# A hybrid decoder layer on one core: split first weight load, bias added by VectorE, router products between output products

## The chip, the core and the metric

The kernel runs on one core of one Trainium2 chip. The metric is the device time of one execution in microseconds. Before the change three runs took 784.14 to 785.39 us, median 784.73.

## What is computed

One layer of a decoder over 256 tokens of width 1024, all in float32:

```python
xn = rms_norm(x, norm_mix_g)
proj = xn @ w_in                      # 1024 x 5120: r, k, v | q, k, v | two gates
y_r = rwkv7_branch(...)               # 8 heads x 64, delta-rule state, three LoRA products
y_m = moba_branch(q, k, v, ...)       # 8 heads x 64, causal softmax
                                      #   logits = q @ k.T + rel_table[t5_bucket(k_pos - q_pos)]
h = sigmoid(gate_r) * (y_r @ w_br_rwkv) + sigmoid(gate_m) * (y_m @ w_br_moba)
x = x + h @ w_out
x = x + hier_moe(rms_norm(x))         # 32 experts, 2 per token: w_gate, w_up, w_down
```

The relative bias depends on k_pos - q_pos and the head only, so that one row of 383 values for each head (`NV`) holds all of it, and the 128 x 256 tile of a head is that row, moved by one for each query.

## The kernel before

The program writes each engine's queue out by hand; every queue runs in order, and semaphores join them. Names that end in `_in` are loads.

*Weights of the first part.* Fourteen chunks of 2 MB pass through ring slots 0 and 1: ten of w_in (`pre_load(c)`, c = 0 to 9), the two branch matrices (10, 11) and the two halves of w_out (12, 13). A chunk is used as two halves g = 2c and 2c + 1. For each half ScalarE writes a rounded copy (`pre_hi(g)`, tile `wh`) and VectorE the remainder (`pre_lo(g)`, tile `wl`), both in three buffers (`NB`); the activations are split in the same way (`xh`, `xl`; `hh`, `hl`). PE makes three products of each pair, 48 matmuls a half in `project(g)`, which counts `half`. `pre_load(c)` waits until both remainders of chunk c - 2 are written (`freed`, count `lo_d`). So SyncE's queue is: x, all constants (`cst`, 808 KB, with identity, head blocks and masks), three small vectors, chunks 0 to 10, then a wait for `y` (the end of the recurrence), expert loads 0 to 2, chunks 11 to 13, and the other expert loads.

*Start.* ScalarE sums the squares of x, waits for the constants, takes the root; VectorE scales x; PE transposes it; VectorE multiplies by the gain (`xnT`), ScalarE rounds (`xh`, four pieces), VectorE subtracts (`xl`, four pieces). After that come `pre_hi(0)` to `(2)` and `pre_lo(0)` and `(1)`. VectorE then makes `xd_` and the three token-shift mixtures `XM` (24 instructions, `xmix`), sets `ES` (an operand with two ones for each head), folds the masks and copies `BT`; only then `pre_lo(2)` and `(3)`. PE's queue is project(0), the bias row (line 1439), 32 small matmuls on `ES` (line 1444), project(1), `lora_in()`, project(2), project(3), `lora_out()`, project(4) and so on to project(11), with the recurrence's small products in between.

*Relative bias.* `bias_rows` is a DRAM tensor of 8 rows. ScalarE's queue stores the rows (line 530) and reads them back skewed, each partition one element on, as `HK` (line 546); `JJ`, the reversed identity, is loaded over the mask `C_M0T` (line 545). For each head, `scores(h)` multiplies `JJ` by `HK` into the bank and adds q times k to it: four matmuls. VectorE's `hmax(h)` takes the maxima of the bank, ScalarE's `exps(h)` the exponentials, `hnorm(h)` divides, PE transposes (`turn`) and multiplies by v (`values`). Heads 0 to 4 stand between the five levels L of the triangular inversion (`level_mask`, `grow`, lines 1572 to 1587), heads 5 to 7 between the state products.

*Output and router.* project(12) to (19) are the gates, g = 20 to 23 the branch products, g = 24 to 27 the products with w_out (`out_half`). VectorE's `mix(g)` joins the branches, `h_lo` writes their remainders. `turn_x2(j)` transposes the new x, `logits(j)` multiplies it by the router's weights. While VectorE chooses experts (`cum`), PE runs `keep_warm(13)`, matmuls whose result nobody reads.

*Experts.* 96 loads of 2.097 MB (gate, up, down for each of 32 experts) go through ten slots. Loads 0 to 9 go out as slots of the first part come free, 7 to 9 after the last `half`; load 10 waits for the first `gate_up`, and each later one for the product that read its slot.

## Time and profile before

| | |
|---|---|
| median of three runs | 784.73 us |
| the profiled execution | 785.57 us, span on the core 783.7 us |
| busy share of the span | PE 79%, VectorE 33%, ScalarE 23%, GpSimd 5% |
| moved | 238.7 MB, 305 GB/s over the span |
| chain that ended last | DMA 44%, PE 43%, VectorE 6% |
| largest line of PE before the experts | 1353 (the split products), 17% of the chain |

The chain is followed backwards from the last instruction, so that its shares name what the end waited for, where busy shares do not. The shares of busy time mix two stages that differ: the part up to the experts, and the experts.

### The profile page before, as it was taken

Reading aid. Unit: us, or ns where it says so; the run is one execution under the profiler, and the core shown is the slowest. Engines: PE = TensorE matmul, PEld = TensorE weight load, DVE = VectorE, ACT = ScalarE, POOL = GpSimd, SP = SyncE. Lnnn points to the kernel's source line nnn. Section 1 sums busy time; section 2 is a strip of 40 time slices with the busy share of each in tenths; the row PEclk is TensorE's granted clock in tenths of the full one; section 3 lists DMA queues with packets and bytes.
Section 4 is the critical chain, followed back from the end, with each engine's and each line's share of the span. In section 5 each row is a group of like instructions: output and inputs, shape, how many; then the busy total and the mean of one; then the engine's idle time right before and its main releaser. Section 6 shows DMA issues by size and latency. Waiting matters only on the chain.

```text
span 783.7 us, 16099 instructions
## 1 busy us (share of the span) xinstructions
PE 615.9 (79%) x7372; PEld 468.3 (60%) x7372; DVE 259.4 (33%) x476; ACT 178.8 (23%) x304; POOL 35.6 (5%) x61
## 2 busy tenths in 40 slices
PE   2499999999999989999886677667667767646655
PEld 1488998788789989867453444344434434423333
DVE  3854896774348583342311001001001000100101
ACT  3434854523336434411000000000000000000000
POOL 3000000000000400000000000000000000000000
PEclk9989999999999999999898879888978887988897
DMA  9634350120026978879999999999999999999992
GB/s 287 217 109 165 108 191 26 37 75 3 4 108 275 370 282 318 322 282 427 420 427 426 421 427 425 423 427 427 422 424 426 424 424 428 422 425 427 423 413 99
DMA packets 35905, 238.73 MB, mean 305 GB/s; under 512 B 2636, under 2 KB 4908, under 8 KB 19452
## 3 DMA queue, kind: packets, MB, share of 16 engines
q1 hardware_dynamic: 33000, 233.62, 73.1%
q10 hardware_dynamic: 1860, 2.72, 1.0%
q0 software_dynamic: 976, 1.33, 0.7%
q8 instruction: 59, 0.97, 0.5%
q14 instruction: 10, 0.08, 0.0%
HBM read 236.61 MB, written 1.06 MB: 303 GB/s over the span
## 4 chain that ended last, share of the span: by engine, by line
DMA 44%; PE 43%; DVE 6%; issue 3%; SPq 2%; ACT 1%; DVEq 0%
DMA ring<-in_w_up_dram 20%; PE bank L1353 17%; DMA ring<-in_w_gate_dram 9%; PE bank L1831 8%; DMA reg<-in_w_gate_dram 5%; DMA reg<-in_w_up_dram 5%; DMA ring<-in_w_in_dram 2%; DMA ring<-in_w_out_dram 2%; PE bank L1823 2%; SPq L391 2%; PE bank L1857 2%; PE bank L1572 1%; PE bank L1587 1%; DVE ring L824 1%; PE bank L1586 1%
## 5 line engine op out<-in xcount | busy, mean ns | idle before, releaser
L1831 PE MATMUL bank<-ring,reg 128*32 128x256 f32 x1248 | 133.2, 491 | 63.0 <-issue 28.5
L1831 PEld LDWEIGHTS bank<-ring,reg 128*32 128x32 f32 x1248 | 69.6, 140 | 101.8 <-issue 90.7
L1353 PE MATMUL bank<-xs,wh 128*128 128x256 f32 x640 | 120.2, 290 | 9.8 <-DVE wl L295 9.8
L1353 PEld LDWEIGHTS bank<-xs,wh 128*128 128x128 f32 x640 | 102.3, 196 | 12.0 <-DVE wl L295 10.1
L1239 DVE TENSOR_TENSOR slab<-bank,reg 64x256 f32<-64x256 f32 x32 | 13.7, 428 | 282.4 <-ACT reg L747 282.4
L1353 PE MATMUL bank<-xs,wl 128*128 128x256 f32 x320 | 91.7, 286 | 0.0
L1831 PE MATMUL bank<-slab,reg 128*32 128x256 f32 x576 | 61.5, 498 | 30.8 <-DMA slab<-in_w_up_dram 11.6
L747 ACT ACTIVATE reg<-bank 64x256 f32<-64x256 f32 x32 | 12.0, 376 | 294.7 <-PE bank L1831 294.7
L295 DVE TENSOR_TENSOR wl<-ring,wh 128x2048 fp32r<-128x2048 f32 x28 | 63.8, 2288 | 28.0 <-ACT wh L290 27.6
L1353 PEld LDWEIGHTS bank<-xs,wl 128*128 128x128 f32 x320 | 62.7, 196 | 0.0
L1831 PEld LDWEIGHTS bank<-slab,reg 128*32 128x32 f32 x576 | 32.1, 142 | 50.6 <-issue 46.3
L290 ACT ACTIVATE wh<-ring 128x2048 fp32r<-128x2048 f32 x28 | 53.2, 1908 | 20.6 <-DMA ring<-in_w_br_rwkv_dram 5.9
L1831 PE MATMUL bank<-reg 128*32 128x256 f32 x224 | 37.1, 505 | 15.2 <-DMA ring<-in_w_up_dram 9.7
L1857 PE MATMUL bank<-ring,slab 128*32 128x256 f32 x640 | 40.4, 393 | 7.5 <-issue 7.0
L1249 DVE COPY slab<-bank 128x256 f32<-128x256 f32 x32 | 13.6, 424 | 92.5 <-PE bank L1857 92.5
L470 POOL TENSOR_TENSOR reg<-slab 128x256 f32<-128x256 f32 x32 | 19.7, 616 | 420.9 <-PE bank L1838 400.1
L1866 PE MATMUL bank<-slab,reg 32*128 32x256 f32 x512 | 36.4, 399 | 0.5 <-DVE slab L1249 0.5
L1857 PEld LDWEIGHTS bank<-ring,slab 128*32 128x32 f32 x640 | 22.9, 112 | 18.0 <-issue 11.0
L1831 PEld LDWEIGHTS bank<-reg 128*32 128x32 f32 x224 | 17.4, 144 | 25.3 <-issue 23.5
L1353 PE MATMUL bank<-wh,xs 128*128 128x256 f32 x128 | 25.2, 296 | 2.8 <-DVE xs L1124 2.8
L1866 PEld LDWEIGHTS bank<-slab,reg 32*128 32x128 f32 x512 | 23.2, 184 | 6.8 <-issue 5.0
L1353 PEld LDWEIGHTS bank<-wh,xs 128*128 128x128 f32 x128 | 21.4, 203 | 3.0 <-DVE xs L1124 3.0
(328 smaller groups left out, 854.2 us busy)
## 6 DMA issues: line engine op xcount, KB each, us to landing
ring<-in_w_up_dram SPq DMA_DIRECT2D x20, 2048.0 KB, 39.1
ring<-in_w_down_dram SPq DMA_DIRECT2D x20, 2048.0 KB, 41.5
ring<-in_w_gate_dram SPq DMA_DIRECT2D x19, 2048.0 KB, 42.0
ring<-in_w_in_dram SPq DMA_DIRECT2D x10, 2048.0 KB, 7.8
slab<-in_w_up_dram SPq DMA_DIRECT2D x9, 2048.0 KB, 38.1
slab<-in_w_down_dram SPq DMA_DIRECT2D x9, 2048.0 KB, 41.8
slab<-in_w_gate_dram SPq DMA_DIRECT2D x9, 2048.0 KB, 42.4
reg<-in_w_gate_dram SPq DMA_DIRECT2D x4, 2048.0 KB, 42.6
```

The lines of the kernel that those rows point to most:

```text
L290: eng.activation(part_view(wh, b, kind), half_view(slot, kind, j), ACT.Copy).then_inc(s["hi"], 1)
L295: eng.tensor_tensor(part_view(wl, b, kind), half_view(slot, kind, j), part_view(wh, b, kind).bitcast(F32), ALU.subtract).then_inc(s["lo_d" ...
L391: sp.dma_start(dst, src).then_inc(slot_in[ORDER[idx % NR]], 16)
L470: pool.tensor_tensor(gmat, bcast(sel_[:, :, e], 2, 4), bcast(bcast(gsel[:, :, e], 2, S), 2, 4), ALU.mult).then_inc(s["gmat"], 1)
L747: act.activation(sg, gu_bank[b][0:64, 0:256], ACT.Silu).then_inc(s["sil"], 1)
L1239: dve.tensor_tensor(hb, gu_bank[b][64:128, 0:256], sg, ALU.mult).then_inc(s["h"], 1)
L1249: dve.tensor_copy(ysb[b], y_bank[b][:, 0:256]).then_inc(s["ysb"], 1)
L1353: ins = pe.matmul(bank_ap, stat[a], mov[b], start=(first and i == 0 and fresh), stop=(last and i == 2), skip_group_check=True)
L1823: ins = pe.matmul(acc[n % 4][:, 0:S * (hi - lo)], rows_, sel_all[:, a, S * lo:S * hi], start=(a == 0), stop=(a == 1))
L1831: ins = pe.matmul(gu_bank[b][32 * j:32 * j + 32, 0:256], xt[k], w[:, k, 256 * (j % 2):256 * (j % 2) + 256], start=(k == 0), stop=(k == KD ...
L1857: ins = pe.matmul(y_bank[b][32 * j:32 * j + 32, 0:256], hTs[:, k, h, :], w[:, h, k, 256 * j:256 * j + 256], start=(h == 0 and k == 0), sto ...
L1866: ins = pe.matmul(acc[j][:, 256 * a:256 * a + 256], wTs[b][32 * j:32 * j + 32, P * a:P * a + P], ysb[b][32 * j:32 * j + 32, :], start=(fir ...
```

## The change

It has four parts.

1. The constants are loaded in three pieces: identity and head blocks, and the two epsilons, ahead; the masks and the rest (`consts2`) after chunk 0. Chunk 0 is loaded as two halves of its columns, the first with a semaphore of its own, `w_first`. GpSimd's lora loads wait for `w_first`. ScalarE makes `wh` 0 and 1 ahead of the pieces of `xh` and issues its own lora loads after them. VectorE sets `ES` and makes `wl` 0 ahead of `xnT`, `wl` 1 and 2 ahead of the mixtures. The vectors are transposed after project(0), and `lora_in()` moves behind project(2). 
2. `bias_rows` becomes 128 copies of the eight rows, written in one store from 8 partitions (1.57 MB; ScalarE's queue, g = 0). The read back at g = 7 takes copy p for partition p with a skew that makes `JJ` needless. `scores(h)` keeps two matmuls; `hmax(h)` adds `HK` and writes the sum to `PR`, from which maxima and exponentials are taken.
3. SyncE sends chunks 1 to 8, waits for `y`, sends expert loads 0 to 2, then chunks 9 to 13. `pre_lo(25)` stands behind `h_lo(1)` and no longer ahead of it.
4. `logits(0)` and `turn_x2(2)` stand ahead of and inside the last product; `keep_warm` has 11 matmuls and not 13.

```diff
--- before.py
+++ after.py
...
 sem_names = (
-    "consts gain vecs vecs2 lora_w lora2 biasc xre "
+    "consts consts2 w_first gain vecs vecs2 lora_w lora2 biasc xre "
...
-bias_rows = nc.dram_tensor("bias_rows", [H, 384], F32).ap()
+bias_rows = nc.dram_tensor("bias_rows", [P, H, 384], F32).ap()
...
 AR = R(O_AR, CT, 2, T)
+TAB = R(O_YM, NV, p1=H)
...
 pads = [A(8208 + i * CT * (T + 1), CT, T + 1) for i in range(3)]
-JJ = cst[:, C_M0T:C_M0T + P]
...
     c = g // 2
-    split_hi(eng, g, g % NB, c % 2, pre_kind(c), g % 2, lambda: eng.wait_ge(pre_in[c % 2], 16 * (c // 2 + 1)))
+    split_hi(eng, g, g % NB, c % 2, pre_kind(c), g % 2,
+             lambda: eng.wait_ge(s["w_first"], 16) if g == 0 else eng.wait_ge(pre_in[c % 2], 16 * (c // 2 + 1)))
...
         sp.dma_start(xin[:, a, :], x[0, P * a:P * a + P, :]).then_inc(x_in[a], 16)
-    sp.dma_start(cst, consts[:, :]).then_inc(s["consts"], 16)
+    sp.dma_start(cst[:, 0:C_MK], consts[:, 0:C_MK]).then_inc(s["consts"], 16)
+    sp.dma_start(cst[:, C_EPS:NCONST], consts[:, C_EPS:NCONST]).then_inc(s["consts"], 16)
+    first = w_in[0].rearrange("(k p) n -> p k n", p=P)[:, :, PCH[0]:PCH[0] + 512]
+    sp.dma_start(half_view(0, "cols", 0), first[:, :, 0:256]).then_inc(s["w_first"], 16)
+    sp.dma_start(half_view(0, "cols", 1), first[:, :, 256:512]).then_inc(pre_in[0], 16)
+    sp.dma_start(cst[:, C_MK:C_EPS], consts[:, C_MK:C_EPS]).then_inc(s["consts2"], 16)
...
-    for c in range(11):
+    for c in range(1, 9):
...
         load(idx)
-    for c in range(11, PRE):
+    for c in range(9, PRE):
...
     pool.dma_start(R(O_G + 768, 8, p1=32), rel_bias[:, :]).then_inc(s["biasc"], 16)
+    pool.wait_ge(s["w_first"], 16)
...
         act.wait_ge(s["rms0"], a + 1)
-    act.wait_ge(s["consts"], 16)
+    act.wait_ge(s["consts"], 32)
     act.activation(st_[:, 4:6], st_[:, 0:2], ACT.Sqrt, scale=1.0 / D, bias=eps).then_inc(s["rms0"], 1)
+    pre_hi(act, 0)
+    pre_hi(act, 1)
+    for q in range(4):
+        act.wait_ge(s["xnT"], 2 * q + 2)
+        act.activation(xh[:, 2 * q:2 * q + 2], xnT[:, 2 * q:2 * q + 2, 1:T + 1], ACT.Copy).then_inc(s["xhi"], 1)
...
     act.dma_start(R(O_YR + CW, CW), g2[0]).then_inc(s["lora2"], 16)
-    for q in range(4):
-        act.wait_ge(s["xnT"], 2 * q + 2)
-        act.activation(xh[:, 2 * q:2 * q + 2], xnT[:, 2 * q:2 * q + 2, 1:T + 1], ACT.Copy).then_inc(s["xhi"], 1)
-    for g in range(NB):
-        pre_hi(act, g)
+    pre_hi(act, 2)
...
         act.activation(lt[:, 1, :], banks[2][:, T:2 * T], ACT.Sigmoid).then_inc(s["lt"], 1)
-        act.wait_ge(s["vec"], 1)
-        act.dma_start(bias_rows[:, 0:NV], R(O_B, NV, p1=H)).then_inc(s["vecst"], 16)
...
                            bias=VT[:, V_W0 + ct:V_W0 + ct + 1]).then_inc(s["sgm"], 1)
-        act.wait_ge(s["vecst"], 16)
...
             act.activation(gg[:, 2 * i:2 * i + 2, :], two(1 + i), ACT.Copy).then_inc(s["gout"], 1)
-        act.wait_ge(s["xlo"], 4)
-        act.wait_ge(s["mfold"], 1)
-        act.dma_start(JJ, bias_consts[:, 768:896]).then_inc(s["hank"], 16)
-        act.dma_start(HK, bass.AP(bias_rows.tensor, 0, [[1, P], [384, H], [1, 2 * P]])).then_inc(s["hank"], 16)
...
         pre_hi(act, g + NB)
-        if g == 1:
+        if g == 0:
+            act.wait_ge(s["vec"], 1)
+            act.dma_start(bias_rows[:, :, 0:NV].rearrange("p h n -> h p n"), bcast(TAB, 1, P)).then_inc(s["vecst"], 16)
+        elif g == 2:
             lora_hidden()
+        elif g == 7:
+            act.wait_ge(s["vecst"], 16)
+            act.wait_ge(s["xmix"], 3)
+            act.dma_start(HK, bass.AP(bias_rows.tensor, P - 1, [[H * 384 - 1, P], [384, H], [1, 2 * P]]))\
+               .then_inc(s["hank"], 16)
...
         for q, (lo, hi) in enumerate(((0, 256), (256, 384))):
-            act.activation(PR[:, h % 3, lo:hi], banks[6 + h % 2][:, lo:hi], ACT.Exp, bias=mx[:, h, q:q + 1],
+            act.activation(PR[:, h % 3, lo:hi], PR[:, h % 3, lo:hi], ACT.Exp, bias=mx[:, h, q:q + 1],
...
+    dve.wait_ge(s["consts"], 32)
+    link(dve.memset(ES, 0.0))
+    dve.tensor_copy(ES.rearrange("p (c n) -> p c n", c=CT)[:, :, 0:2], bcast(bones[:, HD - 1:HD + 1], 1, CT)).then_inc(s["bt"], 1)
+    pre_lo(dve, 0)
...
     xl_part(3)
+    pre_lo(dve, 1)
+    pre_lo(dve, 2)
...
     flink(dve.tensor_copy(VT, banks[1][:, 0:NVEC]), "PT", 1)
-    pre_lo(dve, 0)
-    pre_lo(dve, 1)
+    dve.wait_ge(s["vecmm"], 1)
+    dve.tensor_tensor(TAB, banks[0][0:H, 0:NV], R(O_G + 384, NV, p1=H), ALU.add).then_inc(s["vec"], 1)
+    dve.wait_ge(s["bt"], 2)
+    dve.tensor_copy(BT.rearrange("p c n -> p (c n)"), banks[3][:, :]).then_inc(s["bt"], 1)
...
     link(dve.tensor_scalar(gqk[:, 0:1], VT[:, V_QG:V_QG + 1], HD ** -0.5, None, ALU.mult))
-    link(dve.memset(ES, 0.0))
-    dve.tensor_copy(ES.rearrange("p (c n) -> p c n", c=CT)[:, :, 0:2], bcast(bones[:, HD - 1:HD + 1], 1, CT)).then_inc(s["bt"], 1)
...
         link(dve.memset(p_[:, :, 0:1], 0.0))
+    dve.wait_ge(s["consts2"], 16)
...
     link(dve.tensor_tensor(causal[:, C:P], causal[:, 0:C], id64, ALU.add))
-    dve.wait_ge(s["bt"], 2)
-    dve.tensor_copy(BT.rearrange("p c n -> p (c n)"), banks[3][:, :]).then_inc(s["bt"], 1)
-    dve.wait_ge(s["vecmm"], 1)
-    dve.tensor_tensor(R(O_B, NV, p1=H), banks[0][0:H, 0:NV], R(O_G + 384, NV, p1=H), ALU.add).then_inc(s["vec"], 1)
-    for g in range(2, 4):
-        pre_lo(dve, g)
+    pre_lo(dve, 3)
...
         dve.wait_ge(s["score"], h + 1)
-        bk_ = banks[6 + h % 2]
-        dve.reduce_max(mx[:, h, 0:1], bk_[:, 0:256], AX.X)
-        link(dve.reduce_max(mx[:, h, 1:2], bk_[:, 256:384], AX.X))
+        bk_, pr_ = banks[6 + h % 2], PR[:, h % 3]
+        if h == 0:
+            dve.wait_ge(s["hank"], 16)
+        if h >= 3:
+            dve.wait_ge(s["pT"], h - 2)
+        dve.tensor_tensor(pr_[:, 0:256], bk_[:, 0:256], HK[:, h, :], ALU.add)
+        link(dve.tensor_tensor(pr_[:, 256:384], bk_[:, 256:384], HK[:, h, P:2 * P], ALU.add))
+        dve.reduce_max(mx[:, h, 0:1], pr_[:, 0:256], AX.X)
+        link(dve.reduce_max(mx[:, h, 1:2], pr_[:, 256:384], AX.X))
...
     mix(22)
-    pre_lo(dve, 25)
...
     h_lo(1, 0, 4)
+    pre_lo(dve, 25)
...
-    pe.wait_ge(s["consts"], 16)
+    pe.wait_ge(s["consts"], 32)
...
         ins.then_inc(s["xT"], 1)
-    pe.wait_ge(s["vecs"], 16 * 6)
-    pe.wait_ge(s["vecs2"], 16 * 7)
-    pe.transpose(banks[1][:, 0:NVEC], R(O_K, P, p1=NVEC), ident[0:NVEC, 0:NVEC]).then_inc(s["vecT"], 1)
...
         if g == 0:
+            pe.wait_ge(s["vecs"], 16 * 6)
+            pe.wait_ge(s["vecs2"], 16 * 7)
+            pe.transpose(banks[1][:, 0:NVEC], R(O_K, P, p1=NVEC), ident[0:NVEC, 0:NVEC]).then_inc(s["vecT"], 1)
...
             ins.then_inc(s["bt"], 1)
-        elif g == 1:
+        elif g == 2:
...
             pe.wait_ge(s["qkn"], 2)
-            pe.wait_ge(s["hank"], 32)
...
         bk_ = banks[6 + h % 2]
-        pe.matmul(bk_[:, 0:256], JJ, HK[:, h, :], start=True, stop=False)
-        pe.matmul(bk_[:, 0:256], qb[hp, ct, P:T], kb[hp, ct, :], start=False, stop=True)
-        pe.matmul(bk_[:, 256:384], JJ, HK[:, h, P:2 * P], start=True, stop=False)
-        pe.matmul(bk_[:, 256:384], qb[hp, ct, 0:P], kb[hp, ct, 0:P], start=False, stop=True)\
+        pe.matmul(bk_[:, 0:256], qb[hp, ct, P:T], kb[hp, ct, :], start=True, stop=True)
+        pe.matmul(bk_[:, 256:384], qb[hp, ct, 0:P], kb[hp, ct, 0:P], start=True, stop=True)\
...
     turn_x2(0)
-    for g in (26, 27):
-        ready(g)
-        pe.wait_ge(s["x2"], g - 25)
-        for a in range(TT):
-            ins = out_half(g, a, range(KD))
-        ins.then_inc(s["half"], 1)
-        turn_x2(g - 25)
+    ready(26)
+    pe.wait_ge(s["x2"], 1)
+    for a in range(TT):
+        ins = out_half(26, a, range(KD))
+    ins.then_inc(s["half"], 1)
+    turn_x2(1)
     pe.wait_ge(s["wrg"], 1)
-    for j in range(3):
-        logits(j)
+    logits(0)
+    ready(27)
+    out_half(27, 0, range(KD))
+    turn_x2(2)
+    out_half(27, 1, range(KD)).then_inc(s["half"], 1)
+    logits(1)
+    logits(2)
...
-    keep_warm(13)
+    keep_warm(11)
...
```

## Rows read from the trace of the kernel before

**Rows 1.** Page, part 2: busy tenths in 40 slices of 19.6 us, DMA engines.
```profile
DMA  9634350120026978879999999999999999999992
```

**Rows 2.** Windows: stretch, length; busy (count) of PE, PEld, DVE, ACT, POOL; PEclk, DMA, GB/s.
```profile
56.10:118.80 62.70, 62.70 (x545) 58.25 (x547) 46.91 (x72) 38.24 (x53) 0.00 (x0) 1.00 0.44 153
...
333.40:338.10 4.70, 4.17 (x70) 2.77 (x69) 2.24 (x11) 1.65 (x2) 0.61 (x1) 1.00 0.00 0
...
338.10:764.90 426.80, 302.79 (x3616) 186.83 (x3616) 52.07 (x129) 30.18 (x82) 19.11 (x31) 0.86 1.00 422
```

**Rows 3.** Chain; timeline of SyncE; page, part 6 (count, KB, us to landing).
```profile
263.34 16.10 DMA ring<-in_w_out_dram
...
338.12 0.33 SPq L391 DMA_DIRECT2D ring<-in_w_up_dram  x1
...
ring<-in_w_in_dram SPq DMA_DIRECT2D x10, 2048.0 KB, 7.8
```

**Rows 4.** Timeline: start, us, line [idle before <-releaser]; last row: chain.
```profile
8.71 1.28 ACT L490 ACT_TABLE_LOAD   x1 [1.68 <-DMA reg<-in_consts_dram]
...
21.25 3.71 ACT L290 ACTIVATE wh<-ring 128x2048 fp32r<-128x2048 f32 x2 [2.84 <-DMA ring<-in_w_in_dram]
...
26.57 1.91 ACT L290 ACTIVATE wh<-ring 128x2048 fp32r<-128x2048 f32 x1 [1.61 <-DMA ring<-in_w_in_dram]
...
25.61 0.79 PE L1353 MATMUL bank<-xs,wh 128*128 128x256 f32 x2 [9.81 <-DVE wl L295]
...
27.68 2.28 DVE L821 TENSOR_TENSOR ring<-reg 128x2048 f32<-128x2048 f32 x1
...
30.00 9.59 DVE L824 SCALAR_TENSOR_TENSOR ring<-ring,reg 128x256 f32<-128x256 f32 x24
...
40.18 1.94 PE L1444 MATMUL bank<-reg,ring 128*32 128x128 f32 x32 [5.79 <-DVE ring L830]
...
67.62 0.41 PE bank L1397
```

**Rows 5.** Chain, one VectorE addition, VectorE's windows (busy, count, PEclk, DMA, GB/s), attention.
```profile
151.33 0.63 PE bank L1490 x2
...
152.59 0.42 PE bank L1492 x2
...
187.92 0.43 PE bank L1490 x2
...
204.32 0.42 DVE L1028 TENSOR_TENSOR ring<-bank,reg 128x256 f32<-128x256 f32 x1 [1.11 <-PE bank L1670]
...
144.68:153.42 8.74, 8.51 (x15) 1.00 0.01 2
...
163.16:172.89 9.73, 5.18 (x12) 1.00 0.01 3
```

**Rows 6.** Timeline (DVE, PE), windows and chain around g = 24.
```profile
281.42 2.29 DVE L295 TENSOR_TENSOR wl<-ring,wh 128x2048 fp32r<-128x2048 f32 x1 [2.27 <-ACT wh L290]
...
286.28 2.28 DVE L295 TENSOR_TENSOR wl<-ring,wh 128x2048 fp32r<-128x2048 f32 x1
...
289.76 0.58 PE L1353 MATMUL bank<-wh,xs 128*128 128x256 f32 x1 [2.83 <-DVE xs L1124]
...
289.80:292.00 2.20, 2.20 (x10) 2.20 (x11) 2.13 (x4) 0.63 (x1) 0.00 (x0) 0.50 1.02 432
...
289.76 13.23 PE bank L1353 x96
```

**Rows 7.** Chain, warm-up matmuls, and timeline, DVE, the row that makes cum.
```profile
321.36 6.96 PE bank L1798 x26
...
326.56 0.23 DVE L1190 TENSOR_TENSOR slab<-slab 128x64 f32<-128x64 f32 x1
```

**Rows 8.** ScalarE's DMA queue, 70 to 84 us and 56 to 60: packets, MB, share.
```profile
q10 hardware_dynamic: 1184, 1.11, 26.0%
...
q10 hardware_dynamic: 16, 0.01, 1.7%
```

## The prediction, on record before the changed kernel ran

> **What bounds the kernel now.** I read the slices of the page first. The DMA row is uneven up to about 335 us (slice 17) and stands at 8 and 9 from there to the end [rows 1]. So there are two regimes, and the windows by stage say what each is: from 56.1 to 118.8 us PE is busy for 62.70 of 62.70 us; from 338.1 to 764.9 us it is busy for 302.79 of 426.80, while the DMA engines are full, at 422 GB/s [rows 2]. The SyncE queue shows the hinge. The load issued at 338.12 is the eleventh expert load; it waits for the first gate_up. In the 4.7 us ahead of it nothing moves (0 GB/s) [rows 2, 3]. From it on, 86 loads of 2.097 MB are left: 180.4 MB at 422 GB/s are 427 us, and 338.1 + 427 = 765, where the full stretch ends. What comes after it is the last expert and the output. Hence the rule for the whole sum: **the end moves by as much as the first gate_up moves**, one for one, and nothing after 338 us needs costing, as the change touches nothing there.
>
> Ahead of 338 us the PE queue is the path, with these holes: 9.81 us until the first weight chunk is split, 5.79 us for ES, 2.83 us for the hidden state's low part [rows 4, 6]. After the last of them the granted clock is at its lower level, 0.50 of 2.4 GHz, from 289.8 to 292.0 us [rows 6], and the 32 small matmuls behind the second take 1.94 us [rows 4].
>
> **Part A, the start.** Now: ScalarE begins wh 0 at 21.25 (two pieces, 3.71 us), when chunk 0 has landed behind x and the constants and beside the lora weights; VectorE's wl 0 follows (2.28 us, as wl 25 in [rows 6]), and PE starts at 25.61 [rows 4]. After: only x and the first 256 constant columns are ahead of half a chunk. ScalarE's wait for the constants (1.68 us, to 8.71) goes, so the transposes move about 1.5 us up. Half a chunk has 1 KB rows; the nearest row is the present HK read, also 1 KB rows: 1.11 MB for 26.0% of 14 us of all engines, or 3.6 us [rows 8]. From 6.7 us that gives 10.7 us for the first half. The second shares the engines with the lora loads, which now wait for the first half; I put it at 15.5 us, bounds 14 (no sharing) and 19 (half of the engines' time). It counts, since ScalarE takes wh 1 ahead of the four xh copies: 15.5 + 1.9 for wh 1 + 0.6 for xh 0 + 0.7 for xl 0 = 18.7 us for PE's start. The pieces of xl then come 1.5 us apart (VectorE now does wl 0 first), about PE's pace at the lower clock, and the first product ends at 26.7 instead of 33.4.
>
> The 5.79 us hole goes: ES is ready before the transposes. lora_in moves behind the third product, since xmix now ends later: chunk 1 lands at about 26.3 (26.57 now [rows 4]; smaller rows against moved lora loads), wl 2 is done at 30.5, then the copies of vectors, bias and BT (1.4), xd, 2.28, and 24 pieces, 9.59 us [rows 4]: xmix complete at 43.7, mask folding 46.1, wl 3 at 48.4. PE's own queue: 26.7, transposes and the 32 small matmuls to 28.8 (1.94 us at the lower clock now, about 1.0 at the upper), two products of 5.76 to 40.3, lora_in 7.25 to 47.75, wait 0.65, the fourth product to 54.2. Now the lora outputs begin at 67.62 [rows 4]: **13.4 us earlier**. Both queues arrive together, so a later second half or chunk 1 costs one for one; bounds 9.5 to 14.5. ScalarE's new wait for vec stands behind evac(0) and holds evac(1), which has nothing to do before 34.5; vec comes at 31.2, so it costs nothing.
>
> **Part B, the bias.** PE loses two matmuls a head: 0.63 + 0.42 us in five heads, 0.43 + 0.42 in three [rows 5]: 7.8 us. VectorE gains two additions a head, priced by its bank-and-SBUF add of the same size, 0.42 us [rows 5], and, as an estimate by its columns, 0.28 for 128; back to back 0.65 us. That work stands between the score and its maximum. Heads 2 and 3 absorb it: VectorE is busy for 5.18 of 9.73 us. Head 0 doesn't: 8.51 of 8.74 us [rows 5], nor head 1, which has a wl piece as well, and PE's period falls below 8.7. Following both queues, VectorE's masks, grow and the wl pieces 13 and 14 hold PE for 0.5 us four or five times: 2.6 of 4.2 us are kept from score 0 to score 4. With score 0's own 1.05, three times 0.85, and 0.3 lost where hnorm(7) now stands in front of the last additions: **5.9 us**. Bounds: 7.8 (PE alone) and 7.8 - 8 x 0.65 = 2.6 (all additions on the path). The exponential reads SBUF instead of a bank; I take 0, bounds 0.1 us a head either way.
>
> **Part C, the queue of loads and h_lo.** Three expert loads (6.3 MB) that now stand in front of the last chunks go right after y, near 214 us, into a stretch where the engines rest; chunks 9 and 10 come behind them, still 10 us and 4 us early. So w_out's first half, which took 16.10 us from 263.34 [rows 3], lands in about 8, as a chunk does alone (7.8 [rows 3]). Then wl 24 (281.42, after 2.27 us of waiting for wh) no longer stands in front of the mix that g = 22 has made ready, and wl 25 (2.28 us) moves behind h_lo(1) [rows 6]. h_lo(1) ends near 286.5, before PE has finished g = 23 (289.76 - 2.83 = 286.9). The hole of 2.83 us goes, and with it the lower clock: 13.23 us for 96 matmuls [rows 6] against 11.5 at the upper one. **4.4 us**; bounds 2.8 (clock stays low once) and 4.6.
>
> **Part D, the router.** One logit group (0.87 us) and one transposition (0.48) are put ahead of or inside the last product, which sends loads 7 to 9 out 1.35 us later in relative terms. They cost nothing: the engines rest for 4.7 us before 338 [rows 2]. PE's sum stays. Warm-up matmuls fall from 13 to 11: they end at 328.32 while cum is there at 326.79, and 13 of them with 2 for the later pair are 6.96 us for 26 records, 0.535 each [rows 7]: **1.1 us**, at most 1.5, where cum becomes the bound.
>
> **Part E, the skewed copies.** The write grows from 12 KB to 1024 rows of 1532 B, 1.57 MB, all from 8 partitions. The present one shows 16 packets for 1.7% of 4 us of 16 engines: 68 ns each [rows 8]. 1024 such packets take 4.4 us on sixteen engines and 70 us on one. It starts at 31.2. Chunk 3 is issued at 48.4, needs 7.8 us alone [rows 3] and must be there by 57.3, before ScalarE's lora outputs; its cover is 1.1 us. I take a loss of **1.0 us**, bounds 0 and 8. The read back has 26 us of cover.
>
> Sum: 13.4 + 5.9 + 4.4 + 1.1 - 1.0 = 23.8 us. The profiled execution took 785.57 us (span 783.7); less 23.8 is 761.8. The median of the runs is 0.84 lower: **761.0**.
>
> **Rivals.**
> 1. *The write starves the loads.* It reads 8 partitions only. If these feed it at a fixed rate, it still runs when chunk 3 is called and fills part of the same engines. Chunk 3 at 62 instead of 56 pushes the lora outputs, then key_squares, then PE by 3 to 5 us, and a hole brings the lower clock: 765 to 769. For it: so little cover. Against it: no row shows a slow partition.
> The Trainium skill (SBUF — State Buffer, section "Door 1: The DMA port swizzle") says that a transfer's rate follows the ports its partitions reach: measured 27.6 GB/s for four partitions, one port; by its map eight partitions have two. By that page the write would take, as an estimate, 29 us and end at 60. No row here shows it; by that rule this rival happens.
> 2. *The start comes late.* Second half at 19: each us is lost, 764 to 765.
> 3. *PE takes all.* B gives 7.8, the write nothing, D 1.5: 757.7.
> 4. *Slower: the copies hold ScalarE.* At g = 7 (about 84 us) ScalarE waits for the write, and the evacuations behind it feed PE. From a write of 53 us on, each us is lost; from 53 + 25 = 78 us on (20 GB/s) the kernel is slower, at 90 us by 12: 797. Against it: the 70 us of a single engine are the row's worst.
> 5. *VectorE bounds all heads*: B gives 2.6: 764.
>
> **How the numbers follow.** Forecast 0.45, rival 1 0.22, rival 2 0.10, rival 3 0.10, rival 5 0.08, rival 4 0.03, and 0.02 that start and queue give nothing. The range of 8 in 10 is 757 to 769: it holds rivals 1, 2, 3 and 5. About 0.2% is what a measurement of this kernel can tell from no change. Faster 0.96, within 0.01, slower 0.03.
>
> **What would show it.** In the new profile: PE's first product at 18 to 19 us, no wait for ES, the fourth product ending near 54; no JJ matmuls and a score period of 8.4 to 9.4 us for heads 1 to 3, where it was 9.73; the waits before g = 24 gone with the clock at 1.00; the eleventh expert load at 313 to 315 us, and the same 427 us behind it. If that load comes at 314 and the end is not at 760, my rule is wrong; if it comes late, one of A to E is, and its window says which. Above all a ScalarE wait on w_in between 50 and 65 us would mean rival 1.

## The result, and the profile after

The changed kernel took 774.1 us (median of 4 runs, 772.84 to 774.56); the kernel before, on the same chip, 785.06 us (784.14 to 785.76). The ratio is 0.9865, with a 95% interval from 0.9852 to 0.9877. That is 11 us of gain where 23.8 were forecast, outside the range of 757 to 769. The profiled execution has a span of 772.6 us, where before it was 783.7.

The page, part 2 (40 slices of 19.3 us), DMA row of the changed kernel, answers to [rows 1]:

```profile
DMA  9866361030293878799999999999999999999993
```

The windows from 56.10 us and behind the eleventh expert load (load 10 below), and SyncE's timeline, answer to [rows 2, 3]:

```profile
56.10:118.80 62.70, 51.90 (x440) 47.42 (x439) 41.44 (x66) 33.16 (x47) 0.00 (x0) 0.92 0.55 181
328.52:755.00 426.48, 302.45 (x3616) 186.69 (x3616) 52.07 (x129) 30.20 (x82) 19.09 (x31) 0.86 1.00 422
```

```profile
328.52 0.33 SPq L397 DMA_DIRECT2D ring<-in_w_up_dram  x1
```

Load 10 is issued 9.6 us earlier (338.12 to 328.52). Behind it come the same 427 us at 422 GB/s, so the rule for the sum held; 1.5 us more come from the tail. But from 56.1 to 118.8 us, where PE had no gap, it is now idle for 10.8 us. ScalarE's timeline and the chain of waits show it (start, us, what; answers to [rows 4]):

```profile
11.33 1.91 ACT L290 ACTIVATE wh<-ring 128x2048 fp32r<-128x2048 f32 x1 [2.38 <-DMA ring<-in_w_in_dram]
14.52 1.91 ACT L290 ACTIVATE wh<-ring 128x2048 fp32r<-128x2048 f32 x1 [1.27 <-DMA ring<-in_w_in_dram]
...
27.98 1.91 ACT L290 ACTIVATE wh<-ring 128x2048 fp32r<-128x2048 f32 x1 [7.33 <-DMA ring<-in_w_in_dram]
32.97 0.30 ACTq L581 DMA_DIRECT2D bias_rows<-reg  x1
...
73.14 1.91 ACT L290 ACTIVATE wh<-ring 128x2048 fp32r<-128x2048 f32 x1 [15.41 <-DMA ring<-in_w_in_dram]
```

```profile
50.64 22.48 DMA ring<-in_w_in_dram
...
84.45 1.08 PE bank L1421 x32
85.53 12.64 PE bank L1367 x96
```

The two halves of the first chunk arrive near their forecast times (11.33, forecast 10.7, and 14.52, forecast 15.5). Then the write of the skewed copies goes out at 32.97. Chunk 3, called at 50.64, takes 22.48 us to land, where a chunk takes 7.8 [rows 3], and ScalarE waits 15.41 us for it. That is the signature that the prediction had named for its rival 1. The windows of the changed kernel say how fast the write runs (last two columns: busy share of the DMA engines, GB/s):

```profile
34.00:38.00 4.00, 4.00 (x36) 4.00 (x35) 3.96 (x7) 2.34 (x2) 0.00 (x0) 1.00 0.46 49
38.00:42.00 4.00, 1.66 (x14) 1.46 (x13) 4.00 (x11) 2.30 (x2) 0.00 (x0) 1.00 0.46 48
...
50.00:54.00 4.00, 4.00 (x31) 3.85 (x30) 3.19 (x6) 2.43 (x4) 0.00 (x0) 1.00 0.72 124
54.00:58.00 4.00, 4.00 (x32) 3.48 (x31) 3.86 (x3) 0.60 (x1) 0.00 (x0) 1.00 0.95 237
58.00:62.00 4.00, 4.00 (x21) 2.01 (x20) 0.96 (x1) 0.00 (x0) 0.00 (x0) 1.00 0.67 111
```

The write alone moves 48 to 49 GB/s and keeps 46% of the engines' time busy with it. At 49 GB/s, 1.57 MB take 32 us, to about 65 us. The DMA queues (packets, MB, share of 16 engines' time) show what this does to the loads. The first row is SyncE's queue from 50 to 58 us, the second ScalarE's from 58 to 60, the third SyncE's from 66 to 73:

```profile
q1 hardware_dynamic: 520, 1.05, 37.2%
...
q10 hardware_dynamic: 66, 0.10, 46.1%
...
q1 hardware_dynamic: 692, 1.39, 51.6%
```

By 58 us half of chunk 3 has moved (1.05 MB). From 58 to 60 us no load moves at all, only the write, although the other half is still to come. Once the write is over, the loads keep only 52% of the engines' time busy. (Chunk 4, issued at 58.98, is part of these.) I read this as the second half of chunk 3 standing behind the write, on the half of the engines that carried it, while the others had nothing left to do.

### The profile page after: what moved, and what is told of

It reads as the page before. It is cut to its first block, busy times and chain, and to the rows that moved or that the text cites. A ratio compares the mean times of both kernels' runs of the same rounds, so it can differ in the third digit from the quotient of the medians.

```text
span 772.6 us, 16051 instructions
## 1 busy us (share of the span) xinstructions
PE 606.3 (78%) x7336; PEld 464.9 (60%) x7336; DVE 263.1 (34%) x492; ACT 179.1 (23%) x304; POOL 35.5 (5%) x61
## 4 chain that ended last, share of the span: by engine, by line
PE 43%; DMA 37%; DVE 8%; issue 5%; SPq 4%; ACT 2%; DVEq 0%
DMA ring<-in_w_up_dram 21%; PE bank L1367 17%; DMA ring<-in_w_gate_dram 11%; PE bank L1848 10%; DMA ring<-in_w_in_dram 5%; PE bank L1874 3%; SPq L397 3%; PE bank L1840 2%; PE bank L1883 2%; DVE ring L842 1%; PE bank L1815 1%; DVE wl L295 1%; PE bank L1585 1%; DVE ring L1028 1%; PE bank L1428 1%
## 5 line engine op out<-in xcount | busy, mean ns | idle before, releaser
L1848 PE MATMUL bank<-slab,reg 128*32 128x256 f32 x576 | 58.6, 484 | 32.0 <-DMA slab<-in_w_up_dram 14.3
L295 DVE TENSOR_TENSOR wl<-ring,wh 128x2048 fp32r<-128x2048 f32 x28 | 63.8, 2288 | 25.1 <-ACT wh L290 24.6
L1367 PE MATMUL bank<-ysp,wh 128*128 128x256 f32 x128 | 22.7, 280 | 0.0
```

What stands on the lines that cost most here:

```text
L295: eng.tensor_tensor(part_view(wl, b, kind), half_view(slot, kind, j), part_view(wh, b, kind).bitcast(F32), ALU.subtract).then_inc(s["lo_d" ...
L1367: ins = pe.matmul(bank_ap, stat[a], mov[b], start=(first and i == 0 and fresh), stop=(last and i == 2), skip_group_check=True)
L1848: ins = pe.matmul(gu_bank[b][32 * j:32 * j + 32, 0:256], xt[k], w[:, k, 256 * (j % 2):256 * (j % 2) + 256], start=(k == 0), stop=(k == KD ...
```

## Three points that split the trace

Three points on PE's timeline divide everything ahead of the full DMA stretch: the first score, product 12 (the first behind the attention), and the issue of load 10. From the first score to product 12 is called the attention. For the changed kernel and the kernel before:

```profile
144.22 0.70 PE L1505 MATMUL bank<-ring 64*128 64x256 f32 x2
...
208.51 0.51 PE L1367 MATMUL bank<-xs,wh 128*128 128x256 f32 x2
```

```profile
142.52 0.70 PE L1490 MATMUL bank<-reg 128*128 128x256 f32 x2
...
214.36 0.51 PE L1353 MATMUL bank<-xs,wh 128*128 128x256 f32 x2
```

All kernels below are read in this way. Times are from the profiled execution, the last column is the median of the runs; the kernel before had 784.41, 784.66 and 784.09 us beside the first, second and third group of four.

| kernel | first score | attention | product 12 to load 10 | load 10 | median |
|---|---|---|---|---|---|
| before | 142.52 | 71.84 | 123.76 | 338.12 | 785.06 |
| changed | 144.22 | 64.29 | 120.01 | 328.52 | 774.10 |
| wide write | 133.41 | 67.21 | 117.60 | 318.22 | 762.64 |
| single copy | 133.20 | 64.33 | 117.60 | 315.13 | 759.78 |
| wide write, masks late | 130.18 | 67.16 | 117.60 | 314.94 | 759.50 |
| wide write, old router order | 134.44 | 64.31 | 117.60 | 316.35 | 762.92 |
| before + bias part | 143.03 | 64.32 | 122.14 | 329.49 | 776.70 |
| single copy, bias left out | 133.27 | 62.51 | 118.36 | 314.14 | 760.02 |
| before + a narrow write | 150.15 | 71.85 | 123.42 | 345.42 | 792.30 |
| single copy, masks late | 127.46 | 64.32 | 117.59 | 309.37 | 756.45 |
| source partitions 9 apart | 133.88 | 64.29 | 117.58 | 315.75 | 764.86 |
| source partitions 17 apart | 134.12 | 64.30 | 117.58 | 316.00 | 764.30 |
| before + load order | 142.88 | 71.84 | 117.61 | 332.33 | 779.12 |
| single copy, masks late, low part first | 127.77 | 64.30 | 117.59 | 309.66 | 755.74 |

## Experiments on the write of the skewed copies

**Wide write.** The table is built on all 128 partitions and written from there:

```diff
-        TAB = R(O_YM, NV, p1=H)
+        TAB = R(O_YM, NV)
-                    pe.matmul(banks[0][0:H, 0:NV], R(O_G + 768, H, p1=32), ...
+                    pe.matmul(banks[0][:, 0:NV], R(O_G + 768, P, p1=32), ...
-   act.dma_start(bias_rows[:, :, 0:NV].rearrange("p h n -> h p n"), bcast(TAB, 1, P))
+   act.dma_start(bass.AP(bias_rows.tensor, 0, [[384, P], [384 * P, P // 16], [1, NV]]),
+                 bcast(TAB, 1, P // 16))
```

GpSimd's loads of the bias constants change with it, from two to three, one of them over all partitions; the diff leaves them out.

> The changed kernel, but the 128 copies of the bias table are written from a table that stands on all 128 partitions (16 replicas of the 8 heads, from one matmul with a 128-column stationary) instead of from 8 partitions; bytes, row length and number of packets of the write stay. Theory: the write from 8 partitions ran at 49 GB/s for 32 us and held chunk 3 until 73.1 us, which cost about 11.5 us; from 128 partitions it ends within 5 to 8 us, chunk 3 lands by about 62 us, the first score comes at about 132 us and the time is 761 to 765 us. Rival (the bytes or their direction cost, whichever partitions they come from): the write again takes about 30 us and the time stays at 773 to 775. Rival (chunk 3 is late because the start is reordered): the write is short, chunk 3 still lands at about 70 us, 771 to 773.

Measured: 762.64 us, ratio 0.9727 (0.9710 to 0.9744). The profile's list of DMA issues (KB, us to landing) and ScalarE's timeline:

```profile
bias_rows<-reg ACTq DMA_DIRECT2D x1, 1532.0 KB, 5.7
```

```profile
59.58 1.91 ACT L290 ACTIVATE wh<-ring 128x2048 fp32r<-128x2048 f32 x1 [0.44 <-DMA ring<-in_w_in_dram]
```

The same bytes in the same rows land in 5.7 us, chunk 3 is waited for for 0.44 us instead of 15.41, and the first score comes 10.8 us earlier. The bytes and the reordered start are both cleared, and what is left is where the write is read from. This run also changes the order in which the rows of DRAM are written; the two runs with eight spread partitions below keep the order of the changed kernel, and are fast too.

**Single copy.** One table of 8 rows in DRAM, stored in reverse, so that partition p can read it from offset p, and VectorE reads the result backwards:

```diff
-        bias_rows = nc.dram_tensor("bias_rows", [P, H, 384], F32).ap()
+        bias_rows = nc.dram_tensor("bias_rows", [H, 384], F32).ap()
-   ... bass.AP(bias_rows.tensor, P - 1, [[H * 384 - 1, P], [384, H], [1, 2 * P]])
+   ... bass.AP(bias_rows.tensor, 0, [[1, P], [384, H], [1, 2 * P]])
-   dve.tensor_tensor(pr_[:, 0:256], bk_[:, 0:256], HK[:, h, :], ALU.add)
+   dve.tensor_tensor(pr_[:, 0:256], bk_[:, 0:256], HK[:, h, ::-1], ALU.add)
```

> The changed kernel with a single copy of the table in DRAM (8 rows of 1532 bytes, 12 KB in all, as before the change): the table's columns are stored in reverse, each partition reads it from its own offset, and VectorE's two additions read the result backwards. Theory of the narrow write: nothing is left beside chunk 3, 760 to 764 us, and at most 1 to 2 us below the kernel with the wide write, since that write still moves 1.57 MB. Rival (start order): 771 to 773. If VectorE were slower on reversed reads, its two additions would stand above 0.42 and 0.21 us and up to 8 x that difference would be added.

Measured: 759.78 us, ratio 0.9696 (0.9671 to 0.9721), 24.6 us below the kernel before. The attention takes 64.33 us, as in the changed kernel (64.29), so reading backwards costs nothing. The first score is within 0.2 us of the wide write's, so that a wide write is as good as none, as far as these two traces tell. The profiled executions differ by 2.9 us in the attention (67.21 and 64.33), which the last section takes up; the medians differ by 2.9 us as well, but no run ties that to the edit.

**A narrow write where none was.** The kernel before, with an additional write from 8 partitions whose data nobody needs:

```diff
+        spare_rows = nc.dram_tensor("spare_rows", [191, H, 256], F32).ap()
                 act.dma_start(bias_rows[:, 0:NV], R(O_B, NV, p1=H)).then_inc(s["vecst"], 16)
+                act.dma_start(spare_rows.rearrange("p h n -> h p n"),
+                              bcast(cst[0:H, 0:256], 1, 191)).then_inc(s["spare"], 16)
```

> The kernel before, and one write more: 1.56 MB from 8 partitions to DRAM (191 copies of 256 columns of constants, rows of 1024 bytes), issued right behind the store of the bias table, waited for by nobody before the end. Theory (a write from 8 partitions holds the weight loads beside it, whoever waits for the write itself): it runs for about 32 us, the weight chunk in flight beside it lands 8 to 15 us later, and the time rises by 7 to 13 us. Rival (the loss in the changed kernel needs the waits behind the write or the reordered start): under 2 us slower.

Measured: 792.30 us, ratio 1.0096 (1.0080 to 1.0111), 7.5 us slower. Windows while the write is alone, and ScalarE's wait for the chunk behind it:

```profile
60.00:64.00 4.00, 4.00 (x35) 4.00 (x35) 1.79 (x1) 1.82 (x2) 0.00 (x0) 1.00 0.42 54
64.00:68.00 4.00, 4.00 (x35) 3.87 (x35) 2.29 (x1) 0.64 (x2) 0.00 (x0) 1.00 0.43 49
```

```profile
92.98 1.91 ACT L291 ACTIVATE wh<-ring 128x2048 fp32r<-128x2048 f32 x1 [7.90 <-DMA ring<-in_w_in_dram]
```

The chunk called at 66.92 lands 26.04 us later, and the first score moves by 7.6 us (142.52 to 150.15). The rows are 1 KB here and 1.5 KB in the changed kernel, at about the same rate, so it isn't a fixed cost of each row. The write does its harm in another kernel too, and without anybody waiting for it.

**Which eight partitions.** The wide table again, but each head's row is read from one partition only, at a chosen distance:

```diff
+   act.dma_start(bias_rows[:, :, 0:NV].rearrange("p h n -> h p n"),
+                 bass.AP(TAB.tensor, TAB.offset, [[9 * TAB.ap[0][0], H], [0, P], [1, NV]]))
```

> The kernel with the table on 128 partitions, but the write takes each head's row from one partition only, 8 in all, 9 apart: 0, 9, 18 to 63 (in the changed kernel they were 0 to 7). Bytes, rows, packets and the number of source partitions are those of the changed kernel. From rows: 8 neighbouring partitions gave 49 GB/s and 32 us, 128 gave their write in 5.7 us. Theory 1 (it matters which partitions, not how many): the write takes 6 to 12 us, the time is 762 to 765 us. Theory 2 (it matters how many partitions): again 30 us or more, 772 to 775 us. The Trainium skill (SBUF — State Buffer, Door 1: The DMA port swizzle) puts these 8 partitions on 8 ports and partitions 0 to 7 on two; four times 49 GB/s would be 196 GB/s, an estimate of 8 us.

> The same with the 8 source partitions 17 apart: 0, 17, 34 to 119. Theory 1a (spread partitions are fast, whatever the distance): as with 9 apart. Theory 1b (the partition numbers sort into groups, and here only four groups are reached): the rate lies halfway, about 100 GB/s, the write takes 14 to 18 us and the time is 763 to 768 us. Theory 2 (how many partitions): 30 us or more and 772 to 775 us. The Trainium skill (SBUF — State Buffer, Door 1: The DMA port swizzle) puts these 8 on four ports; twice 49 GB/s would be 98 GB/s, an estimate of 16 us.

Measured: 764.86 us (ratio 0.9758, 0.9744 to 0.9772) and 764.30 us (0.9754, 0.9739 to 0.9769). Windows in the stretch of the write, first 9 apart, then 17 apart:

```profile
38.00:42.00 4.00, 3.40 (x29) 3.19 (x27) 4.00 (x11) 0.66 (x3) 0.00 (x0) 1.00 0.54 202
```

```profile
42.00:46.00 4.00, 2.57 (x12) 1.64 (x14) 4.00 (x12) 1.41 (x2) 0.00 (x0) 0.52 0.50 97
46.00:50.00 4.00, 4.00 (x23) 2.39 (x20) 3.24 (x12) 0.00 (x0) 0.00 (x0) 0.62 0.50 97
```

Eight partitions give 49, 97 or 202 GB/s, depending on which eight they are: neighbours, 17 apart, 9 apart. Theories 2 and 1a fall; the partition numbers sort into groups. At 97 GB/s the 1.57 MB take 16 us, from 35.5 to about 52 us, and chunk 3 is issued at 51.73, so the time hardly shows the difference: what counts is whether the write is out of the way by then.

The packets of ScalarE's queue say where the time goes. The rows are the changed kernel (34 to 50 us), 17 apart and 9 apart (38 to 42), and the wide write (34 to 40):

```profile
q10 hardware_dynamic: 508, 0.78, 46.3%
...
q10 hardware_dynamic: 251, 0.38, 49.4%
...
q10 hardware_dynamic: 527, 0.81, 53.5%
...
q10 hardware_dynamic: 1040, 1.57, 72.8%
```

Share times window times 16 engines, divided by the packets, gives 233, 126, 65 and 67 ns a packet. All three writes from eight partitions keep about half of the engines busy. What their distance changes is how long a packet takes. The Trainium skill (SBUF — State Buffer, section "Door 1: The DMA port swizzle") puts partitions 0 to 7, the eight that are 17 apart and the eight that are 9 apart on two, four and eight of 16 ports; its rule that the rate goes by the ports reached agrees with the three rates, 24 to 25 GB/s a port here beside the 27.6 that the page states.

## Experiments on the other parts

**The bias alone.** The kernel before, with the matmuls of the bias replaced by VectorE's additions (single reversed copy):

```diff
-                pe.matmul(bk_[:, 0:256], JJ, HK[:, h, :], start=True, stop=False)
-                pe.matmul(bk_[:, 256:384], JJ, HK[:, h, P:2 * P], start=True, stop=False)
+                dve.tensor_tensor(pr_[:, 0:256], bk_[:, 0:256], HK[:, h, ::-1], ALU.add)
+                link(dve.tensor_tensor(pr_[:, 256:384], bk_[:, 256:384], HK[:, h, 0:P][:, ::-1], ALU.add))
```

> The kernel before, with only the bias moved from TensorE to VectorE (one copy of the table, stored in reverse and read backwards, so that no row of a write is added). The forecast priced this part at 5.9 us (2.6 to 7.8); the two traces, from the first score to product 12, put it at 7.55 us. Theory: 7 to 8 us faster than before, 776.5 to 777.5. Rival (the forecast's value, since VectorE holds one head in three): 778 to 779. Rival (VectorE becomes the bound of all heads): within 1 us of before.

Measured: 776.70 us, ratio 0.9904 (0.9889 to 0.9919): 7.5 us (6.4 to 8.7) by the ratio. The attention goes from 71.84 to 64.32 us, the same 7.5.

**The bias left out.** The single copy without the two additions; the bias is missing from the scores, so its time prices VectorE's share.

> The kernel with the single copy, without VectorE's two additions per head: the bias is left out of the scores, the rest is computed as it was. It prices what the additions (0.42 + 0.21 us a head) still cost. Theory (in most heads TensorE has work of the other branch while VectorE adds; in heads 0 and 1 it waits): 1 to 2.5 us faster than the kernel with the single copy. Rival (hidden everywhere): 0. Rival (on the path in all eight heads): 5 us.

Measured: 760.02 us, ratio 0.9688 (0.9670 to 0.9706). The attention falls by another 1.8 us (64.33 to 62.51), as expected, but the medians, 760.02 and 759.78, can't tell the two kernels apart. In the profiled execution 0.8 of the 1.8 is given back ahead of load 10, where the clock dips (0.69 from 296 to 300 us).

**The load order alone.** Chunks 9 and 10 behind the first three expert loads, the low part of product 25 behind the state's:

```diff
-            for c in range(11):
+            for c in range(9):
                 pre_load(c)
...
-            for c in range(11, PRE):
+            for c in range(9, PRE):
...
-            pre_lo(dve, 25)
             h_lo(1, 0, 4)
+            pre_lo(dve, 25)
```

> The kernel before, with only the order of the loads around w_out changed (chunks 9 and 10 behind the first three expert loads, and the low part of product 25 behind the first part of the state's). The forecast priced this at 4.4 us (2.8 to 4.6); the traces give 4.54 from product 12 to the end of product 25. Theory: 4.2 to 4.8 us faster than before (779.9 to 780.5). Rival (load 10 waits for something else by then and part of it is given back): 0 to 3 us.

Measured: 779.12 us, ratio 0.9949 (0.9933 to 0.9965): 4.0 us (2.7 to 5.3) by the ratio. The chain of waits has the 576 matmuls from g = 14 to 25 in one piece, where before there were holes at w_out and g = 24:

```profile
230.12 68.70 PE bank L1353 x576
299.30 5.76 PE bank L1353 x48
```

**The router's order taken back**, on the kernel with the wide write:

```diff
-            logits(0)
-            ready(27)
-            out_half(27, 0, range(KD))
-            turn_x2(2)
-            out_half(27, 1, range(KD)).then_inc(s["half"], 1)
-            logits(1)
-            logits(2)
+            ... (the loop over g = 26, 27, then the logits 0 to 2)
-            keep_warm(11)
+            keep_warm(13)
```

> The kernel with the wide write, with the logits back behind output product 27 and 13 warm-up products as before the change. The traces put part D at 0.8 us lost, where 1.1 us gained was forecast: after the change TensorE's granted clock was 0.50 from 309.5 to 315 us against 0.66, 0.50, 0.80 in the stretches of before. Theory (the interleaved order itself loses the clock): 0.5 to 1.5 us faster than the kernel with the wide write, and the clock ahead of the logits is higher. Rival (the clock falls wherever its moment comes, and the two traces only caught different moments): 0.5 to 1.5 us slower, as the removed 2 warm-up products and the moved logits had been priced.

Measured: 762.92 us, ratio 0.9730 (0.9716 to 0.9744), beside 762.64 and 0.9727. Product 12 to load 10 is 117.60 us in both, to the hundredth, so neither theory holds. The timeline shows why, first with 11 warm-up matmuls (22 records, two for each), then with 13 (26 records):

```profile
302.51 4.99 PE L1816 MATMUL bank<-reg 128*128 128x256 f32 x22
308.15 0.41 PE L1821 MATMUL bank<-slab,reg 128*128 128x32 f32 x2 [0.65 <-DVE slab L1209]
```

```profile
300.64 5.86 PE L1812 MATMUL bank<-reg 128*128 128x256 f32 x26
306.33 0.36 PE L1817 MATMUL bank<-slab,reg 128*128 128x32 f32 x2
```

With the clock at 1.00 the 11 matmuls end 0.65 us ahead of cum, VectorE's result, and the 13 end just with it. Both orders wait for VectorE. And the last product, the transpositions and the logits fill PE without a gap, in whatever order, until the last transposition. Nothing was to be had here at the upper clock.

**The masks behind chunk 1**, first on the wide write, then on the single copy:

```diff
-            sp.dma_start(cst[:, C_MK:C_EPS], consts[:, C_MK:C_EPS]).then_inc(s["consts2"], 16)
...
-            for c in range(1, 9):
+            pre_load(1)
+            sp.dma_start(cst[:, C_MK:C_EPS], consts[:, C_MK:C_EPS]).then_inc(s["consts2"], 16)
+            for c in range(2, 9):
                 pre_load(c)
```

> The kernel with the wide write, and the load of the masks is issued behind chunk 1 and not ahead of it. In the changed kernel that issue took SP 3.44 us (4.15 to 7.59) and chunk 1 landed at 27.95, ScalarE waiting 7.33 us for it. Theory: this is why term A came out 2.8 us short; chunk 1 lands at 24 to 25 and the time falls by 1.5 to 3 us against the kernel with the wide write. Rival: chunk 1 lands when its bytes are through whatever is issued ahead (the two loads share the same queue and engines), or VectorE's mixing for the lora products is last anyway, and the time falls by less than 0.5 us.

> The single copy and the masks behind chunk 1, together. With the wide write, moving the masks gave 3.1 us (762.64 to 759.50); with the single copy in place of the wide write 2.9 (759.78). If both add, 756.7; if both act on the same wait (the landing of chunk 1 and the bytes that compete with it), 758.5 to 759.5.

Measured: 759.50 us (ratio 0.9685, 0.9664 to 0.9705) and 756.45 us (0.9645, 0.9628 to 0.9663), 3.1 and 3.3 us less than without, with intervals of the ratio that don't overlap. So the move of the masks has its gain on either kernel. ScalarE's copy of chunk 1 in the single copy without and with the move, and SyncE's queue of the wide kernel with it:

```profile
28.07 1.91 ACT L290 ACTIVATE wh<-ring 128x2048 fp32r<-128x2048 f32 x1 [7.60 <-DMA ring<-in_w_in_dram]
```

```profile
23.84 1.92 ACT L290 ACTIVATE wh<-ring 128x2048 fp32r<-128x2048 f32 x1 [3.70 <-DMA ring<-in_w_in_dram]
```

```profile
3.97 3.31 SPq L358 DMA_DIRECT2D reg<-in_w_dram  x1
...
7.99 0.40 SPq L380 DMA_DIRECT2D ring<-in_w_in_dram  x1
```

The reason that I gave was half wrong. The long issue does not belong to the masks: without them the next load in the queue takes 3.31 us to issue, and chunk 1 goes out 0.5 us earlier, not 3.4. From its issue it then lands in 15.82 us instead of 19.45 (single copy; 18.53 instead of 20.88 with the wide write). What the edit changes is that 0.69 MB of masks no longer lie ahead of it; no run separates these bytes from anything else.

**The low part of product 3 ahead of the masks' folding**, on top of both:

```diff
+            pre_lo(dve, 3)
             link(dve.tensor_scalar(gqk[:, 0:1], VT[:, V_QG:V_QG + 1], HD ** -0.5, None, ALU.mult))
...
-            pre_lo(dve, 3)
```

> The single copy with the masks behind chunk 1 (756.45 us), and the low part of product 3 right behind the mixes, ahead of the folding of the masks. In the trace it ran at 44.19 to 46.48, behind 2.9 us of small operations, and product 3 began at 46.53, but TensorE was busy with the lora products until 45.98. Theory (VectorE's place in the queue was last by only 0.55 us, then TensorE): 0.3 to 0.8 us faster, 755.7 to 756.2, which these rounds can hardly tell. Rival (chunk 3 is freed 2.9 us earlier and what waits for it gains too): 1.5 to 3 us faster.

Measured: 755.74 us, ratio 0.9662 (0.9640 to 0.9683). Load 10 is at 309.66 instead of 309.37, and the intervals overlap: no gain that can be measured. The trace fits the theory all the same. From PE's first product to product 3 it is 28.63 us instead of 29.09, and PE's wait of 0.55 us ahead of product 3 is gone; but in this execution the first product itself began 1.06 us later (18.50 instead of 17.44). The best kernel of the study is the single copy with the masks behind chunk 1, with or without this step: some 3.5% below the kernel before and 2.2% below the changed one (0.9645 / 0.9865).

## Why the prediction was wrong, and where it was right

The issue of load 10 moved by 9.6 us. By stage: start to first score +1.7, attention -7.55, product 12 to load 10 -3.75. The terms:

- **The rule that the end follows load 10** held to about 2 us. From its issue to the end of the span it is 444.1 us after and 445.6 before; the fourteen kernels of the table lie between 443.5 and 445.6.
- **E, the skewed copies, is the step that failed**: "I take a loss of 1.0 us, bounds 0 and 8." The changed kernel against the single copy shows 11.0 us in the first score (144.22 and 133.20), outside the bounds. The 1.0 came from pricing 1024 packets at 68 ns on sixteen engines, 4.4 us. Both factors were wrong for neighbouring partitions: a packet took 233 ns, and the write kept 46% of the engines' time busy, as much as 7.4 engines. 1024 x 233 ns / 7.4 is 32 us, as measured. From all 128 partitions the price of 68 ns was right (67), and so was nearly the time (5.7 us to landing). Rival 1 had the mechanism, with 0.22, and its price of 3 to 5 us was too low. It put chunk 3 at 62 us; it landed at 73.1. The write doesn't just share engines with the chunk: half of the chunk stands behind it. The estimate of 29 us for the write by the Trainium skill (SBUF — State Buffer, section "Door 1: The DMA port swizzle") was near the 32 measured. Then PE, idle for 10.8 us, came back at the lower clock (96 matmuls in 12.64 us, where they take 11.71 in the other kernels).
- **A, the start: 13.4 forecast, 9.3 measured** in the kernel without a costly write, at the lora outputs (67.55 and 58.23) as at the first score (142.52 and 133.20), just under the lower bound of 9.5. PE's start was right (17.96, forecast 18.7). Chunk 1 was late (28.04, forecast 26.3); with the masks behind it, it lands at 23.81. The first lora products therefore began at 42.43, forecast 40.3, and ran in part at the lower clock, 6.46 us for 32 in the single copy; at the upper one they took 3.67 with the masks late. I had counted neither. Two slips in the working cost nothing: 6.7 + 3.6 is 10.3 and not 10.7, where the second half is what counts, and 40.3 + 7.25 is 47.55 and not 47.75, where wl 3 at 48.4 is later anyway. With the masks moved too, the start gives 15.1 us (142.52 to 127.46).
- **B, the bias: 5.9 forecast, 7.5 measured**, in the trace and in the run of that part alone. The mechanism and the bounds held, and so did what VectorE keeps: 7.8 - 5.9 = 1.9 us forecast, 1.8 in the kernel without additions. The mis-sized term is PE's: with no bias on either engine the attention is 9.3 us shorter than before (71.84 and 62.51), where I had summed 7.8 from the durations of the chain [rows 5].
- **C, the load order: 4.4 forecast, 4.54 in the trace** (product 12 to load 10: 122.14 with the bias part alone, 117.60 with both), and 4.0 (2.7 to 5.3) in the runs. In its own trace load 10 moves by 5.8 us (338.12 to 332.33), and 1.6 of that is a dip of the clock that the kernel before had and this one hadn't, taken up under D. The hole and the lower clock behind it are gone, as forecast. One step missed: w_out's first half landed in 12.1 us with the load order alone and 12.7 in the changed kernel, where 8 was forecast. It cost nothing, since h_lo(1) still ended at 286.78 with the load order alone (forecast 286.5).
- **D, the router: 1.1 forecast, 0 measured.** The 0.535 us per warm-up matmul [rows 7] came from a stretch where the clock was down. (The 26 records are the 13 matmuls, two each; the later pair isn't among them, and the price comes out the same.) The windows of the kernel before from 320 us:

```profile
320.00:324.00 4.00, 4.00 (x15) 3.49 (x16) 2.35 (x14) 2.82 (x4) 0.00 (x0) 0.57 1.00 428
324.00:328.00 4.00, 4.00 (x21) 3.51 (x20) 2.64 (x13) 3.63 (x5) 0.00 (x0) 1.00 1.04 436
```

With the clock up, VectorE's cum is last and the warm-up costs nothing. In the changed kernel the clock fell there too, and longer:

```profile
308.00:312.00 4.00, 3.22 (x16) 2.94 (x16) 1.38 (x6) 1.06 (x4) 0.00 (x0) 0.69 0.88 360
312.00:316.00 4.00, 4.00 (x10) 3.14 (x10) 3.45 (x19) 4.00 (x4) 0.00 (x0) 0.50 0.97 412
```

Against the 117.6 us of nine kernels without it, this is worth 2.4 us in the changed kernel (120.01), and 1.6 in the kernel before (123.76 - 4.54 - 117.60). So the changed kernel lost 0.8 us here, where I had written 1.1 down as a gain.

The sum then closes: +1.7 (9.3 gained at the start, 11.0 lost to the write) - 7.55 - 4.54 + 0.8 = -9.6 us at load 10. In medians, the changed kernel against the single copy is 0.9865 against 0.9696, or 13.3 us, which the trace splits into 11.0 for the write and 2.4 for the clock ahead of the first gate_up. With the write taken out, the whole change is worth 23.0 us in the traces (spans of 783.7 and 760.7) and 24.6 in the medians, beside the forecast's 24.8 without its term E. That nearness is partly luck: A was too high by 4.1 us and D by 1.1, B too low by 1.6, and a clock loss of 1.6 us of the kernel before, which no term had, was absent.

## What to carry to other kernels

A DMA that reads few partitions is not priced by its bytes or its packets alone, but by which partitions they are (writing into few was not tried here); write down its end by that rate, and ask which load is in flight then, even where nobody waits for the DMA itself. If copies must go out, take them from many partitions, or from few that lie apart; better, ask whether the copies are needed: here a reversed table and a backward read gave the same skew with a single one. And a duration that was read while the clock was down isn't the price of that instruction once the work around it has moved.

## What I had not expected of the hardware

Eight source partitions at 49, 97 and 202 GB/s, and a load of 2.1 MB beside the slowest of these in 22 to 26 us instead of 8.

PE's granted clock falls at other places in otherwise equal kernels. The attention took 64.3 us in eight of the executions with VectorE's bias and 67.2 in two, those of the wide write and of the wide write with the masks late. From 185 to 190 us, wide write and single copy:

```profile
185.00:190.00 5.00, 5.00 (x113) 4.55 (x111) 1.80 (x6) 0.65 (x3) 0.00 (x0) 0.50 0.01 3
```

```profile
185.00:190.00 5.00, 4.95 (x164) 4.38 (x161) 2.23 (x7) 0.73 (x3) 0.00 (x0) 1.00 0.01 3
```

Such a dip is worth 2.9 us, and the five runs of the wide write lie 3.6 us apart (761.49 to 765.04). Differences of 1 to 3 us between the kernels with 755 to 765 us, such as the 2.9 us between the wide write and the single copy, or the 2 us between the wide write and the two with spread partitions, are therefore not put down to the edits. The move of the masks is the exception, as its intervals are apart and its gain stands in the first score, ahead of these dips. What sets the moment of a dip, and whether the one ahead of the first gate_up belongs to the changed kernel (its four runs had a mean clock of 0.903 to 0.904, the single copy's five 0.909 to 0.918), was not settled.
